# Attention by four-head blocks, modulation units outside attention, block-diagonal retention states

## The edit

- Attention of B and C becomes one pipeline over blocks of four heads and 128 queries (8 blocks in layer 0, 4 in layer 1). Heads are turned as 128-column chunks, two heads at once, inside the mixing units 6 and 8; two score products of a pair use rows 0 to 63 and 64 to 127 of the array. To get heads 0, 2 and 1, 3 as pairs, the weight columns of the query units are read in another order.
- The values are computed transposed, two heads as column tiles, the reciprocal row sums are spread by a product with the identity, and VectorE writes the scaled result to `attnT`, so four of the eight branch chunks need no turning later.
- Layer 0 has its sixteen modulation units in the mixing stage; layer 1 has eight there and eight in the second down projection of layer 0's feed-forward part.
- Retention keeps two heads in one 128x128 block-diagonal state: kept halves come from a multiplication with a 0/1 mask, and key-value and state products have 128 columns.

```diff
-LATE_UNITS = (MOD_BLOCKS - 1) * KC
+TURN_B, TURN_C = 6, 8
+def late_units(layer):
+    return 2 * KC if layer == 0 else KC
+def late_at(layer, u):
+    if layer:
+        return range(u - 1, u) if 1 <= u <= KC else range(0)
+    return range(2 * u - 2, 2 * u) if 1 <= u <= 4 else range(2 * u - 4, 2 * u - 2) if u >= 6 else range(0)
...
+def attention_blocks(layer):
+    return [(m, b, 0, TOK) if b < LBLK else (m, b, SEQ, CTX) for m in range(2) for b in range(blocks_of(layer))]
...
-        modattn = [at(f"modattn{k}", [P, MOD_COLS], F32, region2 + 4 * x) for k, x in enumerate((5120, 0))]
+        modmix = [at(f"modmix{k}", [P, MOD_COLS], F32, region2 + 4 * x) for k, x in enumerate((3072, 5120))]
...
+            def turn_chunk(l, m, j, bank):
+                col = (COL_WQ, COL_GQ, COL_RQ)[m]
+                for b in range(turned_blocks(l, m, j)):
+                    last = nc.tensor.transpose(bank[:, b * P:(b + 1) * P], mix[:, b, col + j * P:col + (j + 1) * P], ident[:])
+                last.then_inc(head_turned, 1)
...
             def mod_unit(l, x):
...
+                n = 2 * KC * l + x
+                pe.wait_ge(modm_landed[n % 2], 16 * (n // 2 + 1))
+                if (l, x) == (0, KC):
+                    pe.wait_ge(mod_added, 2)
+                mod_multiply(psB, 3, x % KC, modmix[n % 2]).then_inc(modm_used, 1)
...
+            def attention(l):
+                items = attention_blocks(l)
+                done = blocks_before(l)
+                final = len(items) - 1
+                def scores(n, pair):
+                    m, b, k0, nk = items[n]
+                    if n:
+                        pe.wait_ge(exp_ready, 4 * (done + n - 1) + 2 * pair + 2)
+                    for a in range(2):
+                        rows = slice(a * HD, (a + 1) * HD)
+                        last = mm(psA[:, 2 * pair + a, 0:nk], turned[m][pair][rows, b * P:(b + 1) * P], turned[m][2][rows, k0:k0 + nk])
+                    last.then_inc(scores_ready, 1)
+                def turn_probs(n, s):
+                    m, b, k0, nk = items[n]
+                    bank = s % 3
+                    pe.wait_ge(exp_ready, 4 * (done + n) + s + 1)
+                    if n and s < 3:
+                        pe.wait_ge(probs_placed, 4 * (done + n - 1) + (4 if s == 0 else s + 1))
+                    if s == 3:
+                        pe.wait_ge(probs_placed, 4 * (done + n) + 1)
+                    for y in range(nk // P):
+                        last = nc.tensor.transpose(psB[:, bank, y * P:(y + 1) * P], expS[:, s, y * P:(y + 1) * P], ident[:])
+                    last.then_inc(probs_turned, 1)
+                def values(n):
+                    m, b, k0, nk = items[n]
+                    v = (COL_WV, COL_GV)[m]
+                    pe.wait_ge(probs_placed, 4 * (done + n) + 4)
+                    pe.wait_ge(attn_done, done + n)
+                    for kv in range(2):
                         for y in range(nk // P):
...
+                            for g in range(2):
+                                mm(psB[g * HD:(g + 1) * HD, 3, kv * P:(kv + 1) * P], mix[:, k0 // P + y, v + kv * HD:v + (kv + 1) * HD],
+                                   expT[:, kv + 2 * g, y * P:(y + 1) * P], y == 0, y == nk // P - 1)
+                    pe.wait_ge(sums_ready, done + n + 1)
+                    for kv in range(2):
+                        for g in range(2):
+                            c = 4 * (n % 4) + kv + 2 * g
+                            last = mm(psB[g * HD:(g + 1) * HD, 3, 256 + kv * P:256 + (kv + 1) * P],
+                                      rowsum[:, c:c + 1].broadcast_to([P, HD]), ident[:])
+                    last.then_inc(values_ready, 1)
+                pe.wait_ge(head_placed, chunks_before(l, 1))
+                for pair in range(2):
+                    scores(0, pair)
+                turn_rows(2 + 3 * l, 1, psB[:, 3])
+                pe.wait_ge(head_placed, chunks_before(l, 2))
+                for n in range(final + 1):
+                    if n:
+                        values(n - 1)
+                    else:
+                        pe.wait_ge(mod_added, 3 * (l + 1))
+                    for pair in range(2):
+                        for s in (2 * pair, 2 * pair + 1):
+                            turn_probs(n, s)
+                        if n < final:
+                            scores(n + 1, pair)
+                        else:
+                            if pair == 0:
+                                pe.wait_ge(heads_ready, 3 * l + 3)
+                            for j in (2 * pair, 2 * pair + 1):
+                                turn_chunk(l, 2, j, psA[:, j])
+                values(final)
...
-                        for hd in range(NH):
-                            last = mm(psB[0:HD, 2 * d + step // 2, (step % 2) * 256 + hd * HD:(step % 2) * 256 + (hd + 1) * HD],
-                                      kdec[:, d, b, hd * HD:(hd + 1) * HD], mix[:, b, COL_RV + hd * HD:COL_RV + (hd + 1) * HD])
+                        for pair in range(2):
+                            cols = slice(pair * P, (pair + 1) * P)
+                            last = mm(psB[:, 2 * d + step // 2, (step % 2) * 256 + pair * P:(step % 2) * 256 + (pair + 1) * P],
+                                      kdec[:, d, b, cols], mix[:, b, COL_RV + pair * P:COL_RV + (pair + 1) * P])
                 last.then_inc(kv_ready, 1)
...
-                    for hd in range(NH):
-                        last = mm(psA[:, b % 2, hd * P:(hd + 1) * P], headsT[:, NH + hd, b * P:(b + 1) * P],
-                                  headsT[:, hd, b * P:(b + 1) * P])
+                    for pair in range(2):
+                        for a in range(2):
+                            rows = slice(a * HD, (a + 1) * HD)
+                            last = mm(psA[:, 2 * (b % 2) + a, pair * P:(pair + 1) * P], turnedR[2 + pair][rows, b * P:(b + 1) * P],
+                                      turnedR[pair][rows, b * P:(b + 1) * P])
                     last.then_inc(qk_ready[l], 1)
...
-                            for hd in range(NH):
-                                last = mm(psB[:, b % 2, d * 256 + hd * HD:d * 256 + (hd + 1) * HD],
-                                          headsT[:, hd, b * P:(b + 1) * P], state[:, before[b][d], hd * HD:(hd + 1) * HD])
+                            for pair in range(2):
+                                last = mm(psB[:, b % 2, d * 256 + pair * P:d * 256 + (pair + 1) * P],
+                                          turnedR[pair][:, b * P:(b + 1) * P], state[:, before[b][d], pair * P:(pair + 1) * P])
                     last.then_inc(ret_ready[l], 1)
...
-                                pe.wait_ge(modf_landed[x], i * 16 + 16)
+                                pe.wait_ge(modf_landed[x], 16 * (k * KC // 2 + i + 1))
                                 mod_multiply(psB, 2, i * 2 + x, modffn[:, x]).then_inc(modf_used, 1)
...
+                        cols = w(s, k * UC, UC)
+                        if u * UC in (COL_WQ, COL_GQ):
+                            cols = [x.rearrange("p (a c d) -> p c a d", a=2, c=2) for x in cols]
...
+                    for x in late_at(l, u):
+                        mod_unit(l, x)
+                    if l == 0 and u == 5:
+                        turn_rows(1, 1, psB[:, 3])
+                    if u in (TURN_B, TURN_C):
+                        turn_heads(l, 0 if u == TURN_B else 1)
                 pe.wait_ge(mix_taken[l], MIX_UNITS + 2)
...
+                attention(l)
...
-                    for c in range(KC):
-                        if c >= 4:
-                            pe.wait_ge(br_lo[l], c - 3)
+                    for k, c in enumerate((0, 1, 6, 7)):
                         col = OUT_COLS[c // 2] + (c % 2) * P
                         for b in range(T // P):
-                            last = nc.tensor.transpose(psA[:, c % 4, b * P:(b + 1) * P], mix[:, b, col:col + P], ident[:])
+                            last = nc.tensor.transpose(psA[:, k, b * P:(b + 1) * P], mix[:, b, col:col + P], ident[:])
...
-                        feed_forward(k, chunks, T, first_part[k], 0, 0, k == 0)
+                        feed_forward(k, chunks, T, first_part[k], 0, 0, True)
...
+                for x in range(late_units(l)):
+                    n = 2 * KC * l + x
+                    block = MOD_BLOCKS - late_units(l) // KC + x // KC
+                    cols = slice(block * MOD_COLS, (block + 1) * MOD_COLS)
                     rows = slice(x % KC * P, (x % KC + 1) * P)
...
+                    if n >= 2:
+                        pool.wait_ge(modm_used, n - 1)
+                    pool.dma_start(modmix[n % 2][:], t["w_mod"][l][rows, cols]).then_inc(modm_landed[n % 2], 16)
...
+            def attention(l):
+                items = attention_blocks(l)
+                done = blocks_before(l)
+                for n, (m, b, k0, nk) in enumerate(items):
+                    first = 4 * (n % 4)
```

(175 more changed lines are left out.)

132 lines of the change are left out of this document (34 added, 98 removed).

## What the kernel has to compute

```python
def dense_attn(q, k, v, sink):                 # context rows of mixers B and C
    s = einsum(q, k) * (d ** -0.5)             # 4 query heads, 2 key/value heads, d = 64
    p = softmax([s, sink] or s); o = p @ v
def window_attn_latent(q, k, v, k_c, v_c, sink): # latent rows of B: context keys, masked local keys, sink
def global_attn_latent(q, k_all, v_all):       # latent rows of C: all 512 keys
def retention_scan(q, k, v, log_gamma, s0, shift):
    def step(state, inp):
        qk = einsum('bhqd,bhkd->bhqk', qc, kc) * decay_in
        o = einsum('bhqk,bhkv->bhqv', qk, vc) + einsum('bhqd,bhdv->bhqv', qc * q_dec, state)
        state = chunk_dec * state + einsum('bhkd,bhkv->bhdv', kc * k_dec, vc)
def reference(...):
    for layer in range(2):
        mod_l = silu(c) @ w_mod[layer] + b_mod[layer]      # 1024 x 6144; the same for the context
        sh1, sc1, g1, sh2, sc2, g2 = split(mod, 6)
        h = rms_norm(x, g_norm1[layer]) * (1 + sc1) + sh1  # latent and context rows
        p = h @ w_in[layer]                                # 1024 x 6656
        a = chunk_mlp; b = window attention; c = global attention; d = retention, both directions
        x = x + g1 * (sum_i sigmoid(gate_i) * (branch_i @ w_branch[i])) @ w_out
        h = rms_norm(x, g_norm2[layer]) * (1 + sc2) + sh2
        x = x + g2 * (swiglu(h) if layer == 0 else top-2-of-8 swiglu experts(h))
```

## Baseline

| what | value |
|---|---|
| median of 3 runs | 1931.4 us (1926.98 to 1935.61) |
| the profiled execution, its own time | 1932.46 us |
| its span, mean granted clock | 1930.5 us, 0.95 |
| PE busy | 1820.3 us, 94% |
| PEld busy | 1584.7 us, 82% |
| DVE, ACT busy | 1109.8 us (57%), 845.3 us (44%) |
| chain that ended last | PE 89%, DVE 5%, ACT 3%, DMA 2%, issue 1% |
| HBM | 336.83 MB read, 175 GB/s over the span |

### One profiled run, no edit

One profiled execution on the slowest core, in us unless ns is written; L12 is line 12 of the kernel. 1 busy time (PEld: TensorE's weight loads), 2 busy tenths in 40 slices (PEclk: granted clock), 3 DMA queues, 4 the chain that ended last, 5 costly groups with the idle time before them and its releaser, 6 DMA issues.

```text
span 1930.5 us, 29646 instructions
## 1 busy us (share of the span) xinstructions
PE 1820.3 (94%) x11250; PEld 1584.7 (82%) x11250; DVE 1109.8 (57%) x1637; ACT 845.3 (44%) x1154; POOL 24.9 (1%) x47
## 2 busy tenths in 40 slices
PE   6998989999998999999979987998899999999997
PEld 3997567788886887788879557998899999999996
DVE  3664544443354333343456434565579888988986
ACT  4424532222224332222343432343577777777773
POOL 0000000000000000000000000000000000000000
PEclk7899997999998999999989897999699999999998
DMA  7324521233232335432333551554489999999994
GB/s 293 117 87 131 197 88 40 70 98 99 88 106 90 102 83 169 148 96 75 91 127 117 181 213 44 153 175 137 156 309 356 317 321 331 349 312 326 345 323 169
DMA packets 288137, 339.17 MB, mean 176 GB/s; under 512 B 12944, under 2 KB 266280, under 8 KB 281904
## 3 DMA queue, kind: packets, MB, share of 16 engines
q1 hardware_dynamic: 280352, 295.17, 47.6%
q0 software_dynamic: 5920, 42.47, 6.3%
q10 hardware_dynamic: 1776, 0.27, 0.1%
HBM read 336.83 MB, written 1.05 MB: 175 GB/s over the span
## 4 chain that ended last, share of the span: by engine, by line
PE 89%; DVE 5%; ACT 3%; DMA 2%; issue 1%; SPq 0%; DVEq 0%; ACTq 0%
PE psA L547 66%; PE psB L547 21%; DMA modattn<-w_mod 1%; PE psA L666 1%; ACT whi L1087 1%; ACT headsT L1087 1%; PE psA L969 1%; DVE hf L1448 1%; DVE wlo L1353 1%; PE psA L632 1%; DVE tmp L1353 0%; DMA xrows<-ctx 0%; ACT L1087 0%; DVE brlo L1353 0%; DVE hlo L1461 0%
## 5 line engine op out<-in xcount | busy, mean ns | idle before, releaser
L1353 DVE TENSOR_TENSOR wlo<-raw,whi 128x1024 fp32r<-128x1024 f32 x212 | 250.2, 1222 | 510.8 <-ACT whi L1087 510.5
L1087 ACT ACTIVATE whi<-raw 128x1024 fp32r<-128x1024 f32 x212 | 212.9, 1052 | 588.1 <-PE psA L547 537.6
L1353 DVE TENSOR_TENSOR elo<-eraw,ehi 128x1024 fp32r<-128x1024 f32 x336 | 397.9, 1221 | 78.2 <-ACT ehi L1087 77.4
L1087 ACT ACTIVATE ehi<-eraw 128x1024 fp32r<-128x1024 f32 x336 | 342.4, 1055 | 106.6 <-PE psB L547 65.1
L547 PE MATMUL psA<-hhi,whi 128*128 128x512 f32 (+1 forms) x864 | 313.9, 363 | 8.8 <-DVE hlo L1461 3.4
L547 PE MATMUL psA<-hlo,whi 128*128 128x512 f32 (+1 forms) x864 | 312.7, 362 | 0.0
L547 PE MATMUL psA<-hhi,wlo 128*128 128x512 f32 (+1 forms) x864 | 312.5, 362 | 0.0
L547 PE MATMUL psA<-ehi,ghi 128*128 128x256 f32 x896 | 257.8, 288 | 0.4 <-ACT glo L1087 0.4
L547 PE MATMUL psA<-ehi,glo 128*128 128x256 f32 x896 | 254.3, 284 | 0.0
L547 PE MATMUL psA<-elo,ghi 128*128 128x256 f32 x896 | 254.3, 284 | 0.0
L547 PEld LDWEIGHTS psA<-hhi,whi 128*128 128x128 f32 x864 | 166.4, 193 | 34.0 <-issue 3.7
(11 more groups left out here) (229 smaller groups left out, 2652.1 us busy)
## 6 DMA issues: line engine op xcount, KB each, us to landing
eraw<-moe_w SPq DMA_DIRECT2D x336, 512.0 KB, 5.4
raw<-w_in SPq DMA_DIRECT2D x104, 512.0 KB, 4.6
modattn<-w_mod POOLq DMA_DIRECT2D x32, 1024.0 KB, 5.2
raw<-ffn_w SPq DMA_DIRECT2D x60, 512.0 KB, 4.2
modfirst<-w_mod SPq DMA_DIRECT2D x8, 1024.0 KB, 16.7
raw<-w_branch SPq DMA_DIRECT2D x16, 512.0 KB, 4.5
raw<-w_out SPq DMA_DIRECT2D x16, 512.0 KB, 4.4
modffn<-w_mod POOLq DMA_DIRECT2D x8, 1024.0 KB, 6.1
```

The lines of the kernel that those rows point to most:

```text
L1087: return nc.scalar.activation(out, in_, func, **k)
L1353: return V.tensor_tensor(out, a, b, op)
```

## Expected

TensorE was taken to set the order of work in attention. Savings of 13 and 18 us in attention, 8 and 3 in retention and 3 in branches sum to 45, taken as 42 for possible weight delays: 1889 us, range 1866 to 1914.

## Timing with the edit

Change in run time: -3.0%.

The kernel takes 1874.2 us (median of 4 runs, 1870.24 to 1875.05) against 1931.7 us before, measured beside it: a ratio of 0.9702, 95% interval 0.9671 to 0.9734, so 57 us less. The profiled execution has a span of 1871.6 us against 1930.5.

| stage | before us | after us | difference |
|---|---|---|---|
| up to the first mixing product | 53.5 | 57.6 | +4.1 |
| mixing, layer 0 | 120.2 | 136.9 | +16.7 |
| attention, layer 0 | 99.8 | 57.5 | -42.3 |
| retention, layer 0 | 32.8 | 22.2 | -10.6 |
| first gates and branches, layer 0 | 34.0 | 30.5 | -3.5 |

A forecast was written before the change was run, and what follows sets the result against it.

The forecast's parts named there:

- early turning: Layer 0: near 5 us, returning in the mixing stage together with sixteen modulation units, 21 us in all.
- what the units cost in attention: Attention, both layers: 1.00 us where a modulation unit stands beside an item, plus waits for modulation loads in layer 1.
- the 18 us that stay: Layer 1 attention: 39 us less, 13 given back in mixing and 8 in feed-forward; 18 stay, mostly load waits.
- The piece of 5.46 us: Layer 1 attention: taken as one of TensorE's waits for modulation loads, 5.46 us long.
- The block: Attention: row and column tiles run side by side; a four-head block takes about 8 us with 512 keys, 5 with 256.
- The fill and the ends: Attention: about 12 us in layer 0 to fill, drain and place retention heads; about 10 us of ends in layer 1.
- The 34 us: Layer 0 attention: 52 us of blocks and about 12 more make 64 us, some 34 less than before.
- The price in the mixing stage: Mixing, which TensorE fills: units and turning return there, 21 us in layer 0 and 13 us in layer 1.
- The 8 us of the feed-forward part: Feed-forward part: layer 1's other eight modulation units, at 1.85 us a pair, cost 8 us there.
- Retention: near: Retention: half of layer 0's state products and four head placements go, saving about 8 us; 3 in layer 1.
- The branches: Branches: their shorter turning gives 3 us more.
- The way to the other side: Tiles run in series, 15 us; twenty mixing units each wait about 3 us, 60 us; ends at 1950 us; chance slower 0.05.

## Afterwards

### Why the prediction was right, and where a term was off

The prediction said 1889 us, range 1866 to 1914; the kernel took 1874.2, 57 us less where 42 were forecast.

**The main cause.** TensorE gets through attention faster in blocks of four heads than in items of one head, and inside the blocks it has its full clock without the modulation units beside them. Attention of both layers fell from 99.8 and 81.4 us to 57.5 and 40.7, 83 us together; the moved units and the early turning gave 35.5 us back in mixing and feed-forward. The move of the units is not the gain: made alone, with the old attention by items, it cost 59 us (1991.6 us), because TensorE then ran layer 0's items at a granted clock of 0.50 (1.2 GHz) though it was busy 32.00 of 32.00 us. With useless products of the same shape put back in the units' places the kernel took 1953.8 us. By these two runs the clock is worth about 70 us there, an estimate: the 38 us won and the 32 us that the useless products take. Blocks ran at 1.00 from 210 to 240 us without any such neighbour. At the same clock, old items would take about 84 and 57 us (an estimate: 100.2 and 73.1 us with the useless products, less 16 of them at 1.0 us in each layer), and blocks take 57.5 and 40.7: 43 us less. Of these, 12 us are array tiles side by side, shown by taking them out of scores and values (13 us by the whole kernel, 1887.3), and about 5 us are turning that now stands in the mixing stage; the rest, about 26 us, is the order of the work, which no run takes apart further. Retention and the branches add 18 us. Blocks with the units left between them were not run.

**The step that failed: what the units cost in attention.** The prediction took the units there as pure cost, 1 us each plus load waits, and said that in layer 1 the 18 us that stay are "mostly the load waits". In that attention (1077.6 to 1159 us) TensorE's products waited for the units' loads only 3.1 us in all, four times, the longest 1.2:

```profile
PE psA L547 <- DMA modattn<-w_mod: 3.1, 4, 1.2
```

The piece of 5.46 us in the chain of waits, which the prediction took for a wait, is the time that a load was under way; TensorE was busy for 4.57 us of it. With the units moved alone layer 1's attention went only from 81.4 to 73.8 us, and layer 0's rose from 99.8 to 135.5. The units also kept the clock up; the prediction has no word on the clock of attention without them. It came out on the right side by luck in this point: the new order held the clock by itself, which nothing in the profile before had shown.

**The block: priced too high.** It said about 8 us for a block of 512 keys and 5 for 256 keys, from tiles that run side by side. Measured: 6.50 and 3.90 (values 1.46, turning twice 0.59, scores twice 0.63). With scores and values not side by side the block of 512 keys takes 8.27 us, close to what was forecast with them. A score product in a row of products is 0.86 us and not the 1.04 of one that stands alone between value products, and the pair of row tiles is 1.06 in place of 1.72, a factor of 1.62. The Trainium skill, "TensorEngine Tiling (Array Packing)", section Theoretical Speedup, gives up to 2x for a dimension of 64 or less; the trace stays under that bound. The fill and the ends were put at 12 and 10 us and were too low: 57.5 less 41.6 us of blocks leaves 15.9 in layer 0, and 40.7 less 26 leaves 14.7 in layer 1. Layer 0's attention thus lost 42 and not 34 us, layer 1's 41 and not 39. The 34 us were a slip as well: 96 us by the row that it read, less 64, is 32.

**The price in the mixing stage: a little high.** It said 21 and 13 us for units and early turning; measured 16.7 and 11.1. A unit was 0.93 us in layer 0 (1.85 a pair) and the early turning 2.9 us where near 5 had been allowed, and the extra 1 MB loads delayed no weights: TensorE was busy 136.92 of 136.92 us. The 8 us of the feed-forward part came as 7.7.

**Retention: near.** It said 8 and 3 us; measured 10.6 and 2.9. With twice as many products of queries and states, each of half the width, the kernel took 9.7 us more, so these wide products carry most of it. How much comes by their count and how much by the granted clock, which rose from 0.62 to 0.77 in layer 0 and was 0.64 with the split products, was not taken apart. The branches gave 4.5 us where 3 were forecast.

**The way to the other side did not come.** It needed tiles in series and 3 us of waits in every mixing unit. Tiles in series cost 13 us where 15 were put, and no mixing unit waited. Its own terms do not give its 1950 us: 15 and 60 us on top of 1889 are 1964.

### What to carry to other kernels

Before moving small wide products out of a stage of narrow ones, read the granted clock of that stage with and without them: TensorE can be busy all the time and still run at half its clock, and then the work that left was not in the way. Look also at the pauses at the start of the stage, where the clock fell here. If the stage is made denser and the work moved in the same step, time each half alone. A product's price for a new order is read from a row of the same products, not from one that stands alone between two others.

### What the runs showed of the hardware that was not expected

- Busy is not enough for the clock. In 32 us with TensorE busy 32.00 the granted clock was 0.50, with items of two score products' records, four turns and eight value records; the same items ran at 1.00 in a later stretch of the same execution, and at 1.00 where four column-tiled products of 512 columns (1.00 us) came after every second item. The Trainium skill, "TensorE: Matmul & The Clock Gate", section What's actually happening, lets the clock follow how busy TensorE has been recently. By that alone this stretch would have run at the full clock, so here trace and page differ and the measurement decides.
- Turns by themselves brought the clock back: TensorE made 24 of them and nothing else from 194.03 to 199.28 us, and the granted clock rose from 0.50 to 1.00 at their end. The Trainium skill, "TensorE: Matmul & The Clock Gate", section Part 4: PE-mode transpose, says that transposes do not count as busy in the same way. The trace does not bear that out for these float32 turns, so the turns in an item do not by themselves explain its low clock.
- Two score products of 64 rows and 512 columns side by side took 1.06 us, over all 128 rows in series 1.72, and of 64 rows on the same rows of the array 1.98 us, though with nothing else in line around them.
- Sixteen value products, each on 64 columns of the array, with the four sums, took 2.33 us when neighbours used different column tiles and 2.94 us tile after tile.
